# Stick-breaking attention: row tiles 4 to 7 of a head ahead of row tiles 0 to 3

**Profiler page.** How to read it: one execution, slowest core, us unless ns; L and a number is a source line. 1 busy time by engine, 2 the same in 40 slices (tenths; PEclk the granted TensorE clock), 3 DMA queues, 4 the chain that set the end, 5 groups by cost and what they waited for, 6 DMA issues and landing times. The chain is left out here.

```text
span 2242.3 us, 30036 instructions
## 1 busy us (share of the span) xinstructions
PE 2117.4 (94%) x10120; PEld 1720.0 (77%) x10120; DVE 1282.2 (57%) x1863; ACT 759.5 (34%) x1329; POOL 920.6 (41%) x729
## 2 busy tenths in 40 slices
PE   3999999999999999999999699997899999999999
PEld 3788888887777777777777488885688888888887
DVE  5468686852467567566576565557644444444444
ACT  3233343311345445445445410003432232323232
POOL 2323231322434434444443243333855555555552
PEclk9999999998999999999999699999999999999999
DMA  3211121222431431432532452221211111111112
GB/s 106 47 38 48 35 56 26 61 70 62 96 84 36 103 79 42 103 69 52 103 55 71 167 195 84 76 74 47 75 57 38 56 56 41 34 56 56 56 56 75
DMA packets 137776, 153.85 MB, mean 69 GB/s; under 512 B 7664, under 2 KB 112112, under 8 KB 137728
## 3 DMA queue, kind: packets, MB, share of 16 engines
q1 hardware_dynamic: 136000, 150.07, 24.5%
q10 hardware_dynamic: 1728, 3.15, 0.4%
HBM read 107.06 MB, written 20.97 MB: 57 GB/s over the span
## 5 line engine op out<-in xcount | busy, mean ns | idle before, releaser
L123 POOL TENSOR_TENSOR w_hi<-w_raw,w_ones 128x64 fp32r<-128x64 f32 x88 | 40.0, 454 | 719.1 <-PE gla_g L147 314.9
L478 POOL TENSOR_TENSOR sb_rows<-sb_beta,sb_rest 128x128 f32<-128x128 f32 (+7 forms) x128 | 166.8, 1308 | 252.4 <-DVE sb_rest L833 252.4
L833 DVE TENSOR_TENSOR_SCAN sb_rest<-sb_rest 128x128 f32<-128x128 f32 (+7 forms) x128 | 204.6, 1606 | 35.3 <-ACT sb_beta L684 35.3
L126 POOL TENSOR_TENSOR w_lo<-w_raw,w_hi 128x1024 fp32r<-128x1024 f32 x88 | 216.5, 2460 | 7.3
L839 DVE TENSOR_TENSOR sb_wt_lo<-sb_t,sb_wt_hi 128x512 fp32r<-128x512 f32 x192 | 106.2, 553 | 172.2 <-ACT sb_wt_hi L692 170.3
L692 ACT CAST sb_wt_hi<-sb_t 128x512 fp32r<-128x512 f32 x192 | 92.5, 482 | 234.7 <-PE sb_t L577 233.5
L147 PE MATMUL sb_g<-h_hi,w_hi 128*128 128x512 f32 x544 | 162.4, 424 | 3.7 <-DVEq L737 3.7
L147 PE MATMUL sb_g<-h_lo,w_hi 128*128 128x512 f32 x544 | 155.9, 412 | 0.0
L147 PE MATMUL sb_g<-h_hi,w_lo 128*128 128x512 f32 x544 | 153.8, 407 | 0.0
L577 PE MATMUL sb_t<-ident,sb_rows 128*128 128x128 f32 x576 | 102.9, 290 | 31.7 <-DVE sb_wt_lo L839 31.6
L147 PE MATMUL gla_g<-h_hi,w_hi 128*128 128x512 f32 x480 | 130.1, 406 | 2.1 <-DVEq L1287 2.1
(11 more groups left out here) (328 smaller groups left out, 5072.2 us busy)
## 6 DMA issues: line engine op xcount, KB each, us to landing
w_raw<-w_in SPq DMA_DIRECT2D x64, 512.0 KB, 8.2
ff_raw_g<-w_ffn_gate SPq DMA_DIRECT2D x11, 1024.0 KB, 5.4
ff_raw_u<-w_ffn_up SPq DMA_DIRECT2D x11, 1024.0 KB, 5.8
ff_raw_d<-w_ffn_down SPq DMA_DIRECT2D x11, 1024.0 KB, 4.9
sb_qs<-sb_q_st SPq DMA_DIRECT2D x32, 256.0 KB, 5.1
sb_kh<-sb_k_st SPq DMA_DIRECT2D x32, 256.0 KB, 5.1
sb_kl<-sb_k_st SPq DMA_DIRECT2D x32, 256.0 KB, 5.0
mp_sig<-gates_t SPq DMA_DIRECT2D x16, 512.0 KB, 4.3
```

What stands on the lines that cost most here:

```text
L123: self.nc.gpsimd.tensor_tensor(hi[:, 0:64], raw[:, 0:64], self.ones[:], ALU.mult)
L126: self.nc.gpsimd.tensor_tensor(lo, raw, hi, ALU.subtract).then_inc(self.ready, 1)
L478: nc.gpsimd.tensor_tensor(rows[tb // 4][:, tb % 4, 0:width], beta[:, n % 2, 0:width], rest[:, n % 2, 1:width + 1], ALU.mult).then_inc(row_ ...
L833: nc.vector.tensor_tensor_scan(back, back, back, 1.0, ALU.mult, ALU.bypass).then_inc(scanned, 1)
```

**Starting point.**

| | us |
|---|---|
| time, median of 3 runs | 2242.39 (2240.91 to 2243.27) |
| profiled execution, its own time | 2244.22 |
| its span in the profile | 2242.3 |
| PE busy in the span | 2117.4 (94%) |
| DVE busy | 1282.2 (57%) |
| POOL busy | 920.6 (41%) |
| ACT busy | 759.5 (34%) |

**Task.**

```python
def stick_breaking_attention(q, k, v):
    """A[t,s] = beta[t,s] * prod_{s<j<t}(1-beta[t,j]), s<t."""
    scale = dh ** -0.5
    def block(i):                                   # 128 rows of a head
        z = jnp.einsum('bhtd,bhsd->bhts', qb, kf) * scale
        mask = key_pos[None, :] < q_pos[:, None]
        log_not = jnp.where(mask, jax.nn.log_sigmoid(-z), 0.0)
        after = lax.cumsum(log_not, axis=3, reverse=True) - log_not
        w = jnp.where(mask, jnp.exp(jax.nn.log_sigmoid(z) + after), 0.0)
        return jnp.einsum('bhts,bhsd->bhtd', w, vf)
```

**Modification.** The order of the score steps of a head becomes tb = 4, 5, 6, 7, 0, 1, 2, 3, and the weight steps of half g = 1 (8 of them, j = 0 to 7) come ahead of those of g = 0 (4, j = 0 to 3). The large score steps of the second head stand in slots 10, 12, 13 and 14, its small ones in 15 to 18; before, its small ones stood in 9, 11, 12, 13 and its large ones in 14 to 17. The transposes of V for the next pair go from slots 25 and 27 to 26 and 27, with the upper half first. The waits follow the order. No instruction is added or taken away; all shapes stay.

```diff
--- before.py
+++ after.py
@@ -309,9 +309,9 @@
 
 
 SLOTS = 32
-SCORE_SLOT = [0, 1, 2, 3, 4, 5, 6, 7, 9, 11, 12, 13, 14, 15, 16, 17]
-SCORE_STEPS = [(hh, tb) for hh in range(2) for tb in range(TT)]
-WEIGHT_STEPS = [(hh, g, j) for hh in range(2) for g in range(NH) for j in range(4 * g + 4)]
+SCORE_SLOT = [0, 1, 2, 3, 4, 5, 6, 7, 10, 12, 13, 14, 15, 16, 17, 18]
+SCORE_STEPS = [(hh, 4 * g + b) for hh in range(2) for g in (1, 0) for b in range(4)]
+WEIGHT_STEPS = [(hh, g, j) for hh in range(2) for g in (1, 0) for j in range(4 * g + 4)]
 WEIGHT_SLOT = 7
 NSC, NWT = len(SCORE_STEPS), len(WEIGHT_STEPS)
 STACKS = 12
@@ -321,7 +321,8 @@
 SB_TILES = FIRST_UNITS + 4 * (PAIRS - 1) + LAST_GATES
 LAST_LATER = 2
 MS_SLOT = [6, 10, 13, 17]
-V_SLOT = [25, 27]
+V_SLOT = [26, 27]
+V_PARTS = (1, 0)
 SPREAD_SLOT = [14, 18]
 
 
@@ -544,7 +545,7 @@
                     if step == 1:
                         for half in range(NH):
                             spread_k_rs(0, half, 4)
-                for part in range(2):
+                for part in V_PARTS:
                     transpose_v(part, 7)
                 for eighth in range(8):
                     fill(0, 3, eighth, 6)
@@ -571,7 +572,7 @@
                     e, g, j = WEIGHT_STEPS[m]
                     first = max(j, 4 * g)
                     if j == 0:
-                        pe.wait_ge(row_ready, 2 + NSC * it + 8 * e + 4 * g + 4)
+                        pe.wait_ge(row_ready, 2 + NSC * it + 8 * e + 4 * (1 - g) + 4)
                     pe.wait_ge(lo_ready, t_uses(it) + m + 1)
                     for tb in range(first, 4 * g + 4):
                         ins = nc.tensor.transpose(T[:, (tb - 4 * g) * P:(tb - 4 * g + 1) * P],
@@ -582,7 +583,7 @@
                     e, g, j = WEIGHT_STEPS[m]
                     a = max(j - 4 * g, 0) * P
                     if j == 0:
-                        pe.wait_ge(o_free, 4 * it + 2 * e + g + 1)
+                        pe.wait_ge(o_free, 4 * it + 2 * e + (1 - g) + 1)
                     pe.wait_ge(lo_ready, t_uses(it) + m + 2)
                     o, hi, lo = O[0:SB_DH, a:HALF], wt_hi[:, m % 2, a:HALF], wt_lo[:, m % 2, a:HALF]
 
@@ -617,7 +618,7 @@
                         if not last and s in V_SLOT:
                             if s == V_SLOT[0]:
                                 pe.wait_ge(z_free, NSC * (it + 1) + 2)
-                            transpose_v(V_SLOT.index(s), g_uses(it) + 7)
+                            transpose_v(V_PARTS[V_SLOT.index(s)], g_uses(it) + 7)
                 rounds(pe, PAIRS, body)
 
             @block.scalar
@@ -647,7 +648,7 @@
 
                 def high_v(prep, part, used=None):
 
-                    act.wait_ge(vt_done, 2 * prep + part + 1)
+                    act.wait_ge(vt_done, 2 * prep + V_PARTS.index(part) + 1)
                     if used is not None:
                         act.wait_ge(av_done, used)
                     nc.scalar.copy(v[:, 4 * part:4 * part + 4, :, 0, :], v_block(part)).then_inc(v_high, 1)
@@ -716,7 +717,7 @@
                             if s in (20, 24):
                                 copy_vt((s - 20) // 4, g_uses(it) + 5)
                             if s == V_SLOT[1] + 1:
-                                high_v(it + 1, 0, NWT * it + (NWT - 4) + 2)
+                                high_v(it + 1, V_PARTS[0], NWT * it + (NWT - 4) + 2)
                             if s == 28:
                                 gate(it + 1, 0, g_uses(it) + 6)
                         elif s - LAST_LATER in (4, 8, 12, 16):
@@ -726,7 +727,7 @@
                         if 0 <= m - 1 < NWT and WEIGHT_STEPS[m - 1][2] == 4 * WEIGHT_STEPS[m - 1][1] + 3:
                             copy_o(it, *WEIGHT_STEPS[m - 1][:2])
                     if not last:
-                        high_v(it + 1, 1, NWT * (it + 1) + 2)
+                        high_v(it + 1, V_PARTS[1], NWT * (it + 1) + 2)
                         gate(it + 1, 1, g_uses(it) + 6)
                 rounds(act, PAIRS, body)
 
@@ -794,14 +795,14 @@
                                             ).then_inc(split_done, 1)
 
                 def sum_o(it, e, g):
-                    dve.wait_ge(half_copied, 4 * it + 2 * e + g + 1)
-                    if e == 0 and g == 0:
+                    dve.wait_ge(half_copied, 4 * it + 2 * e + (1 - g) + 1)
+                    if e == 0 and g == 1:
                         dve.wait_ge(ot_out, 16 * (it + 1))
                     nc.vector.tensor_tensor(ot[e * SB_DH:(e + 1) * SB_DH, g * HALF:(g + 1) * HALF],
                                             O[0:SB_DH, :], o_low[:], ALU.add).then_inc(o_free, 1)
 
                 def low_v(prep, part):
-                    dve.wait_ge(v_high, 2 * prep + part + 1)
+                    dve.wait_ge(v_high, 2 * prep + V_PARTS.index(part) + 1)
                     at = [v[:, 4 * part:4 * part + 4, :, x, :] for x in range(2)]
                     nc.vector.tensor_tensor(at[1], v_block(part), at[0], ALU.subtract).then_inc(v_ready, 1)
 
@@ -863,14 +864,14 @@
                             if s in (15, 19):
                                 low_k(it + 1, (s - 15) // 4)
                             if s == V_SLOT[1] + 1:
-                                low_v(it + 1, 0)
+                                low_v(it + 1, V_PARTS[0])
                             if s == 29:
                                 q_root(g_uses(it) + 3)
 
                         if 0 <= m - 1 < NWT and WEIGHT_STEPS[m - 1][2] == 4 * WEIGHT_STEPS[m - 1][1] + 3:
                             sum_o(it, *WEIGHT_STEPS[m - 1][:2])
                     if not last:
-                        low_v(it + 1, 1)
+                        low_v(it + 1, V_PARTS[1])
                 rounds(dve, PAIRS, body)
 
 
```

**Outcome.** Run time went up by 2.3%.

The changed kernel takes 2292.09 us (median, 2289.12 to 2294.72) against 2242.83 us for the kernel before (now the median of four runs): 2.27% slower, ratio 1.0227 with a 95% interval of 1.0215 to 1.0238. The span of the profiled execution is 2287.2 us against 2242.3.

What follows compares the result with a forecast made beforehand. TensorE bounds the attention, only its waits move: seven pairs at net minus 0.8 us (minus 3, plus 0.8, plus 1.4) give minus 6, the last pair minus 2.5; about minus 8, so 2235 us, range 2224 to 2248.

Steps and rivals of the forecast that it cites:

- The gain: TensorE's waits for wt_lo behind long scans, about 3.3 us in each of seven pairs, mostly go: minus 3 us a pair.
- the stop at slots 6 and 7: First weight step in slot 7 needs row tile 7; K's later copy precedes slot 6's mean squares: plus 0.8 us a pair.
- Durations: Times used in the estimates: scan of 1024 columns 3.3 us, its multiplication 2.0, K's root and split 1.6, slot about 2.3.
- The crowding in slots 11 to 17: Second head's long scans share VectorE with K's root and split (1.6 us) in slots 11 to 15: plus 1.4 us a pair.
- The last pair: In the eighth pair the 2.9 us behind the last long scan go, as short scans stand last: minus 2.5 us.
- The strongest counter-case: ScalarE/GpSimd lag holds TensorE 3 us at slots 6, 7, VectorE 2 at 15 to 17: plus 1.7 a pair, 2252; slower 0.17.

**Why the prediction was wrong.**

The forecast was a gain of 8 us, to 2235; the measured outcome is a loss of 49 us. A slot is one step of the loop body of 32 slots that handles a pair of heads; a row is the output of one score step, and a long row has 640 to 1024 columns.

**The main cause.** Four long rows in a run, at the start of a head, take longer in the chain of sigmoid (ScalarE), scan (VectorE) and multiplication (GpSimd) than the four slots they have, and rest and beta, which hold the sigmoids until the multiplication is done, have only two buffers. So the sigmoid of the short row behind them waits for GpSimd (ScalarE's waits for the rows: 59.8 us before, 102.4 after), and as ScalarE and TensorE run in order, TensorE stops at slot 6 for a score buffer (27.6 us with slot 4, from none) and at slot 17 for the mean squares of Q (17.3 us, from 6.8). In the order before, short rows opened each head, and weight steps or a slot without a score step followed the long ones. With a third buffer, and nothing else changed, the new order took 2254.95 us in place of 2292.09, and the old order 2232.14 in place of 2240.66. That is 37.1 us against 8.5 (10.7 if the old order is taken at 2242.83), so 26 to 29 of the 49 us are this wait and what the clock adds to it.

**Where the time of a pair lies.** Seven of the eight pairs took 7.2 us more each. TensorE's idle time in them rose by 26.0 us (3.7 a pair) and its busy time by 24.1 us (3.4 a pair) for the same 3026 matmuls. Its waits, a pair: 3.3 us more for score buffers, 1.5 for the mean squares of Q, 1.9 for the sum of O, 0.4 for the copy of K, and 2.9 less for wt_lo, VectorE's part of a weight step, and 0.3 less for V.

**The gain was read rightly.** The prediction said that TensorE's waits for wt_lo, 31.6 us, stand behind long scans, and that about 3 us of them go in each of seven pairs. In those pairs they fell from 21.7 to 1.4 us, 2.9 a pair. This part held.

**The step that failed first: the stop at slots 6 and 7, put at 0.8 us a pair.** It measured 3.3 us. The prediction worked out when the last long row would be ready for the weight step of slot 7: 16.4 us after the body's start, with the scan of that row from 11.2 to 14.3. In one pair of the trace (1046 to 1140 us) the scan ran from about 12.0 to 14.3 us, and the multiplication ended at 17.8. But TensorE reached that weight step only at 22.3 and did not wait there: the chain had a nearer end that the estimate left out. The short row of slot 4 has to wait for the third long row to leave its buffer, and slot 6 for that short row's score buffer. TensorE had come to the score step of slot 6 at 14.0 us and stood until 16.6; with 0.36 us at slot 4 that is 2.95 us in this pair. The wait that the prediction had in mind shows once the third buffer has taken this one away: TensorE then waits 6.3 us in seven pairs for the rows at slot 7, 0.9 a pair.

**Durations were taken from the order before, where they held other overlaps.** The prediction read a scan of 1024 columns as 3.3 us, longer than a slot, K's split as 1.6 us, and a multiplication of 1024 columns as 2.0. The first two are means of instructions that had started behind a multiplication on GpSimd; in the changed kernel these scans mostly took 2.3 us, as long as a slot, and K's split 0.66. There the multiplications behind them took longer instead, in the run of long rows at the start above all. In the changed kernel the row of 896 columns started 0.17 us behind a scan of 1024 columns and took 3.68 us; the scan took its usual 2.29. In the kernel before, the same two met the other way round: the row of 896 columns started first, at 1123.37, and took 1.77 us, and the scan that started at 1123.58 took 3.71:

```profile
1123.58 3.71 DVE L833 TENSOR_TENSOR_SCAN sb_rest<-sb_rest 128x1024 f32<-128x1024 f32 x1
```
```profile
1123.37 1.77 POOL L478 TENSOR_TENSOR sb_rows<-sb_beta,sb_rest 128x896 f32<-128x896 f32 x1 [3.79 <-DVE sb_rest L833]
```

Whoever starts second takes about its own time after the first has ended (1.56 us of 1.77, and 2.15 of 2.29). So scan and multiplication of neighbouring rows run one after the other, and a long row costs the chain about 4 us (2.3 + 1.8) where a slot has 2.3. The Trainium skill, page "SBUF — State Buffer", section "Who interferes with whom", says that a VectorE instruction with two inputs in SBUF and a GpSimd instruction that reads SBUF contend for a shared port pair, which it calls an exclusive lock, and that the order of issue decides who is blocked. By that rule, this case's trace agrees: 3.68 and 3.71 us in place of 1.77 and 2.29. No run took this overlap away by itself, so its share of the loss is not shown.

**The crowding in slots 11 to 17, put at 1.4 us a pair, was too small and half of it had another cause.** The prediction had VectorE's long scans share these slots with K's root and split. Measured: 1.5 us a pair more for the mean squares of Q and 1.9 for the sum of O. The first is not VectorE's load: VectorE's busy time in the seven pairs fell (386.8 to 364.7 us), the sigmoid in front of Q's square waits for GpSimd's row, and with a third buffer, VectorE's work and order unchanged, the wait went from 17.3 to 7.7 us. The sum of O stands behind the scan of 1024 columns and K's split; before, no half of weight steps ended in slot 15. Moving the sum ahead of the scan, with three buffers, made the kernel 15 us slower and turned the wait into one for wt_lo (10.4 to 36.3 us). So that place for it does not help; which place would is open.

**The clock was left out.** The sum held waits alone. In the 9 us behind the first of the two stops of about 2.5 us the granted clock was 0.65, in 12 us around and behind the second 0.72, and over the seven pairs 0.95 against 0.98. TensorE's busy time rose by 24.1 us there for the same matmuls, about as much as its idle time. No run changed the clock by itself; this is read from the two traces.

**The last pair gave nothing: 2.5 us forecast.** It took 74.7 us against 74.3. Its waits for wt_lo fell only from 9.9 to 8.5 us, one of 2.46 us still among them, and two stops for score buffers in its slots 4 to 6 took 3.3 and 1.3 us.

**The strongest counter-case named the right places.** It said that the lag of ScalarE and GpSimd behind four long rows would hold TensorE for 3 us at slots 6 and 7, and VectorE for 2 more at 15 to 17, plus 1.7 us a pair and 2252 us in all. The first stop was about right (3.3 us), the second too small (3.4, with the sum of O). It fell 40 us short mainly because it had no term for the clock (3.4 us of busy time a pair), and because it too counted on a gain in the last pair.

**What stays open.** With three buffers in both, the new order is still 22.8 us slower. TensorE then waits 17.9 us for the sum of O, 9.4 for the rows at slot 7 and 16.4 less for wt_lo. Leaving 2.7 us of scan work a pair out of the second head closed about 6 us of that gap and no more, so the crowding on VectorE may be a part of it and is not shown to be all. The wait at slot 7 is new: the weight steps now ask for the longest row first. No run took it away by itself. ScalarE still waits 47.0 us for GpSimd's rows there, against 2.5 in the old order with three buffers, so the ring may still be too short; a fourth buffer was not tried.

**What to carry to other kernels.**

When steps of unequal length go through a ring of buffers, follow the ring step by step for the new order: who frees the buffer that each step needs, and when. Long steps in a run need either more buffers or short steps in front, and an in-order engine hands a stop on to work that has nothing to do with it, so making one wait vanish may only show the next: with the short steps of the first head two slots later the score buffer's wait was gone, and the kernel took 2293 us, as without that move. Look for instructions of the same shape with different durations, and for what ran beside them, before putting one in a sum: a new order can exchange which of two engines is held up. If an idle gap of 2 to 3 us on TensorE is new, ask what the granted clock did behind it in the trace.

**What the runs showed of the hardware.**

A VectorE scan and a GpSimd multiplication, both with their inputs in SBUF, hardly ran side by side: a row of 896 columns took 1.77 us when it started ahead of the scan and 3.68 us when it started 0.17 us behind it, and a scan of 1024 columns took 2.29 us when it started first and 3.71 us when it started 0.21 us behind such a multiplication. K's split (two inputs in SBUF, 512 columns) took 0.66 us in the changed kernel and, started 0.06 us behind a multiplication in the kernel before, 1.80 us. TensorE's granted clock fell to a mean of 0.65 over the 9 us after a stretch in which it was idle for 2.9 of 7 us.
